# Up-projection of four-tile items begins with three pairs of chunks in two column parts

## The edit

For items of four tiles, the first three pairs of chunks, not two, are computed ahead of the eviction loop, and in two column parts, not three: P1 (two tiles) and P23 (the last two tiles). P1 of the first pair stands before the transposes of the third tile, P1 of the second and third pair before those of the fourth; P23 of all three pairs follows. Six banks are held, not four. Items of three tiles keep the order they had.

```diff
--- before.py
+++ after.py
@@ -1109,14 +1109,26 @@
                         held.add(up_mm(j, half, c0, c1, rr))
             c2, c3 = tl[ntl - 2]["col"], tl[ntl - 1]["col"]
             P1, P2, P3 = (0, c2, xres[:ntl - 2]), (c2, c3, xres[ntl - 2:ntl - 1]), (c3, N, xres[ntl - 1:])
-            up_pair(0, P1)
-            norm_post(l, 1, tl[ntl - 2], ntl - 2)
-            up_pair(1, P1)
-            up_pair(0, P2)
-            norm_post(l, 1, tl[ntl - 1], ntl - 1)
-            up_pair(1, P2)
-            up_pair(0, P3)
-            up_pair(1, P3)
+            npre = 3 if ntl == 4 else 2
+            if ntl == 4:
+                P23 = (c2, N, xres[ntl - 2:])
+                up_pair(0, P1)
+                norm_post(l, 1, tl[ntl - 2], ntl - 2)
+                up_pair(1, P1)
+                up_pair(2, P1)
+                norm_post(l, 1, tl[ntl - 1], ntl - 1)
+                for jj in range(3):
+                    up_pair(jj, P23)
+            else:
+                up_pair(0, P1)
+                norm_post(l, 1, tl[ntl - 2], ntl - 2)
+                up_pair(1, P1)
+                up_pair(0, P2)
+                norm_post(l, 1, tl[ntl - 1], ntl - 1)
+                up_pair(1, P2)
+                up_pair(0, P3)
+                up_pair(1, P3)
+
             def gate_mul(j):
                 ub = j % 4
                 S.op("act", lambda e: e.activation(out=ug[ub][:, C0:N], in_=ug[ub][:, C0:N], func=ACTF.Gelu),
@@ -1130,7 +1142,7 @@
                     j = 2 * f + pi
                     ub = j % 4
                     for half, (c, ubuf, ures) in enumerate(((j, ug[ub], ugr[ub]), (22 + j, uv[ub], uvr[ub]))):
-                        if j < 2:
+                        if j < npre:
                             bk = pre_bk[(j, half)]
                             held.discard(bk)
                         else:
```

## What the kernel has to compute

```python
def conv_ffn(xn, conv_hist, w_up, conv_w, conv_b, w_down):   # D_MODEL 1024, D_FF 2816
    h = xn @ w_up                                            # (B, T, 2*D_FF)
    T = h.shape[1]
    h_ext = jnp.concatenate([conv_hist.astype(h.dtype), h], axis=1)
    hc = conv_b
    for j in range(CONV_WIDTH):
        hc = hc + conv_w[j] * h_ext[:, j:j + T]
    gate, val = jnp.split(hc, 2, axis=-1)
    y = (jax.nn.gelu(gate, approximate=False) * val) @ w_down
    return y, h_ext[:, -CONV_HIST:]

def trunk_layer(x, ...):
    ...
    x = x + mix
    y, conv_state = conv_ffn(rms_norm(x, lp['norm_ffn']), conv_hist, lp['w_up'], ...)
    x = x + y
```

## Where the time went without the edit

| what | value |
|---|---|
| time, median of 3 runs | 3499.92 us (3494.68 to 3857.46) |
| the profiled execution | 3497.84 us, span 3496.3 us on its slowest core |
| spans of the cores | 3462.9 to 3496.3 us |
| TensorE busy | 3388.6 us, 97% of the span |
| VectorE busy | 2131.3 us, 61% |
| ScalarE busy | 1841.9 us, 53% |
| GpSimd busy | 711.1 us, 20% |
| up-projection matmuls (line 1099) | 7488, 1267.0 us busy |
| their share of the chain that ended last | 33% |
| eviction of a chunk: ScalarE line 1138 | 739 ns mean |
| VectorE lines 1146 and 1149 | 698 and 703 ns mean |

### Profiler output for the unedited kernel

How to read it: one execution, slowest core, us unless ns; L and a number is a source line. 1 busy time by engine, 2 the same in 40 slices (tenths; PEclk the granted TensorE clock), 3 DMA queues, 4 the chain that set the end, 5 groups by cost and what they waited for, 6 DMA issues and landing times.

```text
span 3496.3 us, 60837 instructions; the slowest of 8 cores (3462.9 to 3496.3 us)
## 1 busy us (share of the span) xinstructions
PE 3388.6 (97%) x19428; PEld 1689.5 (48%) x19428; DVE 2131.3 (61%) x3125; ACT 1841.9 (53%) x3827; POOL 711.1 (20%) x1477
## 2 busy tenths in 40 slices
PE   5989999998999999998999999999999999999999
PEld 2544444443444444454556544444444444445555
DVE  3655747556475665746476666574756557484756
ACT  4545636454464545545556554554646465463644
POOL 1220403114041220404031112030302103030303
PEclk9999999999999999999999999999999999999999
DMA  8999988779576574869557544434444443444554
GB/s 160 201 179 205 203 201 202 206 184 181 205 199 199 170 195 178 191 231 197 224 187 271 200 157 159 167 124 181 169 166 164 173 155 138 177 156 183 187 220 147
DMA packets 105074, 646.32 MB, mean 185 GB/s; under 512 B 15093, under 2 KB 16405, under 8 KB 39739
## 3 DMA queue, kind: packets, MB, share of 16 engines
q1 hardware_dynamic: 89819, 545.62, 44.5%
q0 software_dynamic: 14944, 96.81, 17.7%
HBM read 674.27 MB, written 93.45 MB: 220 GB/s over the span
## 4 chain that ended last, share of the span: by engine, by line
PE 90%; DMA 5%; DVE 2%; ACT 1%; issue 1%; SPq 0%; DVEq 0%; ACTq 0%; POOL 0%; POOLq 0%
PE psb L1099 33%; PE psb L1195 17%; PE psb L1053 7%; PE psb L957 6%; PE psb L995 6%; PE psb L694 3%; PE psb L603 3%; PE psb L962 3%; PE psb L1000 3%; DMA wslot<-wsc 3%; PE psb L550 2%; PE psb L890 1%; PE psb L914 1%; PE psb L939 1%; PE psb L643 1%
## 5 line engine op out<-in xcount | busy, mean ns | idle before, releaser
L1099 PE MATMUL psb<-xnT,wslot 128*128 128x512 bf16 (+6 forms) x7488 | 1267.0, 329 | 14.7 <-DVE xnT L553 14.3
L1099 PEld LDWEIGHTS psb<-xnT,wslot 128*128 128x128 bf16 x7488 | 668.6, 97 | 607.9 <-issue 26.4
L1138 ACT ACTIVATE PT<-psb,pv 128x512 f32<-128x512 f32 (+3 forms) x792 | 579.8, 739 | 291.4 <-PE psb L1099 289.7
L1195 PE MATMUL psb<-wslot,actT 128*128 128x512 bf16 (+2 forms) x2948 | 653.8, 383 | 34.4 <-DMA wslot<-wsc 25.0
L1149 DVE SCALAR_TENSOR_TENSOR PT<-psb,pv,PT 128x510 f32<-128x510 f32 (+3 forms) x792 | 556.6, 703 | 84.9 <-DVE PT L1146 3.2
L1146 DVE SCALAR_TENSOR_TENSOR PT<-psb,pv,PT 128x511 f32<-128x511 f32 (+3 forms) x792 | 552.9, 698 | 68.8 <-ACT histp L1142 37.4
L1028 DVE TENSOR_TENSOR xsl<-psb,xsl 128x512 f32<-128x512 f32 x384 | 265.4, 691 | 481.2 <-PE psb L1195 374.4
L1195 PEld LDWEIGHTS psb<-wslot,actT 128*128 128x128 bf16 (+2 forms) x2948 | 289.8, 99 | 387.7 <-issue 52.2
L1124 POOL TENSOR_TENSOR actT<-PT 128x512 bf16<-128x512 f32 (+3 forms) x360 | 424.9, 1180 | 1.8 <-POOL PT L1152 1.8
L1152 POOL TENSOR_TENSOR PT<-PT,corrp 128x2 f32<-128x2 f32 x704 | 141.7, 201 | 1223.3 <-DVE PT L1149 1024.4
L573 ACT ACTIVATE sq<-psb 128x512 bf16<-128x512 f32 (+4 forms) x92 | 50.9, 555 | 613.5 <-PE psb L643 545.0
(11 more groups left out here) (131 smaller groups left out, 2940.5 us busy)
## 6 DMA issues: line engine op xcount, KB each, us to landing
wslot<-wsc SPq DMA_DIRECT2D x390, 1024.0 KB, 7.4
wslot<-wun POOLq DMA_DIRECT2D x62, 1024.0 KB, 16.2
wsc<-wun POOLq DMA_DIRECT2D x104, 256.0 KB, 6.9
wsc<-wslot SPq DMA_DIRECT2D x25, 1024.0 KB, 16.0
xsl<-xp SPq DMA_DIRECT2D x35, 512.0 KB, 14.3
xmid<-xsl SPq DMA_DIRECT2D x33, 512.0 KB, 3.0
xsl<-xmid SPq DMA_DIRECT2D x33, 512.0 KB, 11.6
wslot<-wyb SPq DMA_DIRECT2D x16, 1024.0 KB, 6.2
```

What stands on the lines that cost most here:

```text
L1099: S.op("pe", lambda e, k=k, bk=bk: e.matmul(out=psb[bk][:, c0:c1], lhsT=wuv[:, k, half * 256 + pi * 128: half * 256 + (pi + 1) * 128], rhs ...
L1138: S.op("act", lambda e, bk=bk, c=c, ubuf=ubuf: e.activation(out=ubuf[:, C0:N], in_=psb[bk][:, C0:N], func=ACTF.Identity, bias=pvc(l, OFF_C ...
L1195: S.op("pe", lambda e, kc=kc, bk=bk, cs=cs, n=n, wdv=wdv, cb=cb, k0=k0, k1=k1: e.matmul(out=psb[bk][0:n, 0:512], lhsT=actT[:, kc, cs], rhs ...
```

## Timing with the edit

Run time stayed within half a per cent, up by 0.36%.

| what | before | after |
|---|---|---|
| time, median of 8 runs each | 3496.28 us | 3507.52 us |
| ratio | | 1.0036, 95% interval [1.0025, 1.0047] |
| profiled execution, span of the slowest core | 3496.3 us | 3506.0 us |
| idle of TensorE before the up-projection, until VectorE's `xnT` | 14.3 us, 23 times | 25.9 us, 23 times |

The change made the kernel a little slower: 0.36% of 3496.28 us is 12.6 us, by the interval 8.7 to 16.4 us.

A forecast was written before the change was run, and what follows sets the result against it. The prediction took TensorE to bound the kernel where the change acts; +0.8 us per item over 13 four-tile items, +10.6 us on 3497 us, gave 3508 us, range 3499 to 3518.

The forecast's parts named there:

- TensorE bounds this stage: Up-projection of a four-tile item: TensorE, busy 97% of the span, sets the time; its matmuls have one gap, 0.58 us.
- narrow column parts cost next to nothing: Up-projection: sixteen 256-column matmuls take 1.74 us, in two 128-column parts about 1.79; wide saves about 0.02 us per item.
- The size of the gap: After the last tile's transposes begin, matmuls resume 2.09 us later with nothing ready between; idle grows to about 1.5 us.
- the net of +0.8 us per item: Four-tile item: matmuls resume at 2063.40 instead of 2062.56, with 0.02 us less left to do.
- The sum: Whole kernel: +0.8 us in each of 13 four-tile items gives +10.6 us on 3497 us.
- The rival: Matmuls after the third pair wait over 5 us per item for evictions, about 3580 us; slower given 0.02.

## Afterwards

### Why the prediction was right

The main cause, shown: the joint part of the last two tiles needs the fourth tile's columns at once, so nothing stands any more between that tile's transposes and the matmuls that wait for them. TensorE's idle time there rose from 0.58 to 1.48 us per four-tile item, its waits for VectorE's columns from 14.3 to 25.9 us in all, and the kernel by 12.6 us (ratio 1.0036). When the same three pairs in two parts were kept and only the last tile's transposes were put ahead of the third pair's first part, the waits fell to 6.3 us, the rest being those of the three-tile items, and the time to 0.999 of the kernel before. With two pairs and four banks, but the joint part and nothing behind the transposes, the waits were 25.9 us again: neither the third pair nor the six banks are needed for the loss.

- That TensorE bounds this stage, so that a gap in it is paid in full: right. The idle time grew by 0.90 us and the whole stage of the item by 0.86 us.
- That narrow column parts cost next to nothing: right. Eight transposes of 128 columns issue in 0.44 us, sixteen matmuls of 256 in 1.74 us and eight of 512 columns in 1.73 us (894.67 to 896.40 on core 1 before), that is 55, 109 and 216 ns each, almost exactly by columns. The Trainium skill, page TensorE: Matmul & The Clock Gate, section "Wait — 56ns, not 53.3ns?", gives 55.6 ns for 128 and 215.7 ns for 512 columns at full clock; the trace agrees. Joining parts therefore saved nothing that could pay for the gap.
- The size of the gap: right. The prediction took the 2.09 us from the first of the last transposes to the next matmul from the trace before, and reckoned that after the change no matmul would run in them. They measured 2.08 us. The idle time was forecast at about 1.5 us and measured 1.48 us; the net of +0.8 us per item measured 0.86 us.
- The sum: 13 items gave +10.6 us on 3497 us, so 3508 us; measured were +12.6 us (8.7 to 16.4) and 3507.52 us. The stage accounts for 11.2 us, which is also what the mean of the eight cores' spans gained in the profiled executions. The remaining 1.4 us lies inside the interval and was not looked into. That 3508 meets 3507.52 to half a microsecond is partly luck: the start was taken some 2 us too high (3507.52 less 12.6 is 3494.9) and the growth 2 us too small.
- The rival, that six held banks leave too few and stall the matmuls, fell: in a kernel with six held banks and three parts the up-projection of a four-tile item was shorter than before (77.11 against 77.77 us), and neither there nor in the changed kernel does the profile show a matmul of the up-projection that waits for an eviction.
- What the prediction left out: a change of one stage can also move the cores' spans against each other. It did not matter for this change: over the runs the slowest and the fastest core lay 29.7 us apart after it and 30.4 us before. But in a kernel with the two column parts and only two early pairs the stage grew by 13.4 us and the mean of the spans by 13.6 us, and the slowest core by only 6.3 us, since the cores lay 14.7 us apart.

### What to carry to other kernels

Where one engine prepares a piece for the engine that bounds the stage, count the bounding engine's ready work between the hand-over and the first use: here it must last 1.65 us, the 2.09 us from the first transpose to the first matmul that uses its result, less the 0.44 us of the transposes themselves. Work placed ahead of the hand-over fills nothing once the input is ready; placed behind it, the same sixteen matmuls were worth about 1.4 us per item (78.63 against 77.21 us). And judge a small change in one stage by that stage's length and by the mean of the cores too. With two column parts and only two early pairs the slowest core showed half of the stage's loss (6.3 of 13.4 us). With three early pairs in three parts it gained 7 us, and the mean of the cores gained nothing.

### What the runs showed of the hardware

Waits of TensorE for weights cost more than their own length here. In the profiled execution of the kernel before, core 1 waited 38.8 us for DMAs and core 3 17.2 us; all waits of TensorE together were 99.0 and 77.3 us, 21.7 us apart. Their spans lie 33.4 us apart, at a mean granted clock of 0.991 and 0.996. A stretch of core 1 shows the clock falling in such a wait. TensorE waited 3.82 us for weights until 867.85, ran four matmuls, and waited 6.70 us more until 876.41 (columns: window, length, TensorE busy with its number of instructions, granted clock, DMA share, GB/s):

```profile
862.08:864.03 1.95, 1.95 (x33) 1.00 0.97 172
864.03:867.85 3.82, 0.00 (x1) 0.83 1.02 161
867.85:869.71 1.86, 1.86 (x4) 0.50 0.83 172
869.71:876.41 6.70, 0.00 (x1) 0.50 0.92 274
876.41:879.00 2.59, 2.58 (x7) 0.50 0.54 218
879.00:882.00 3.00, 3.00 (x13) 0.80 0.73 112
882.00:886.00 4.00, 4.00 (x20) 1.00 0.93 242
```

The granted clock was 1.00 until the first of these waits, fell within it to 0.50, the lower level of 1.2 GHz, stayed there through the second, and was back at full speed by 882. The four matmuls of 512 columns after the first wait took 1.86 us; at full clock, from 837.71 on, six of them took 1.46 us. The gap of the changed kernel, 1.48 us between long runs of matmuls, shows nothing of the kind:

```profile
2064.00:2066.27 2.27, 0.80 (x12) 1.00 0.11 47
2066.27:2070.00 3.73, 3.73 (x35) 1.00 0.02 4
```

The clock is 1.00 in the gap and behind it, and the mean granted clock of the eight cores is 0.994 before and after the change. So, as far as these rows show, the change paid for its gaps with their length alone.
